# Two expert sets of a mixture-of-experts layer: the wide expert's rounds move earlier in each set, and gathers and spreads move between other work

### Which function is being tuned?

```python
def moe_swiglu(h, w_router, b_router, w_gate, w_up, w_down):
    t = h.reshape(B * S, D)
    probs = jax.nn.softmax((t @ w_router) + b_router, axis=-1)
    top_p, top_i = lax.top_k(probs, TOP_K)                     # TOP_K = 2
    top_p = top_p / jnp.sum(top_p, axis=-1, keepdims=True)
    combine = jnp.sum(one_hot(top_i, N_EXPERTS) * top_p[..., None], axis=1)
    y = jnp.zeros_like(t)
    for e in range(N_EXPERTS):                                 # 8
        y = y + combine[:, e:e + 1] * swiglu(t, w_gate[e], w_up[e], w_down[e])
    return y.reshape(B, S, D)

def swiglu(h, w_gate, w_up, w_down):
    return (jax.nn.silu(h @ w_gate) * (h @ w_up)) @ w_down
```

### What does the change do?

- In both sets the order of units is now a list: the wide rounds are placed after narrow unit 1, 4, 6, 9, 11, 14, 16 of 21 (first set) and 1, 3, 5, 6, 8, 10, 11 of 14 (second set), so the last units of a set are narrow ones. The stream of weights follows the same order. The wide hidden tile gets a second buffer, and `yw` a place of its own.
- Turning and spreading the wide output ("turn", "spread") are now extras between the last narrow units of the set. Behind the last down product only the narrow outputs are spread.
- The second set's gather is split into wide columns ("gather") and narrow columns ("near"), run as extras in the last two places of the first set.
- The first set's gather (`gather_set`) runs between the down chunks of the first expert, two of eight blocks behind each of the chunks 1 to 4.
- Copies of the turned wide output are all made on DVE, where ACT made half of them.

```diff
 SLIM_FROM = [2, 1]
 SLIM_PLACES = [places[first] for places, first in zip(GROUPS, SLIM_FROM)]
 
-Unit = namedtuple("Unit", "member round wide fill fills turn down downs")
+WIDE_AFTER = [[1, 4, 6, 9, 11, 14, 16], [1, 3, 5, 6, 8, 10, 11]]
+BASE = HALF * 3
+
+Unit = namedtuple("Unit", "member round wide fill fills silu turn down downs")
+Extra = namedtuple("Extra", "kind at half fill")
 
 
 def plan_groups():
 
-    fill = turn = down = 0
-    plans = []
-    for places in GROUPS:
-        units = []
-        for r in range(EJ):
-            for i in [1, 0] + list(range(2, len(places))):
+    fill = silu = turn = down = 0
+    plans, extras = [], []
+    for g, places in enumerate(GROUPS):
+        narrow = [(i, r) for r in range(EJ) for i in range(1, len(places))]
+        order = []
+        for count, unit in enumerate(narrow):
+            order += [(0, r) for r, after in enumerate(WIDE_AFTER[g]) if after == count] + [unit]
+        wide_end = order.index((0, EJ - 1)) + 2
+        later = {wide_end + 1: [("turn", st, half) for st in range(TT) for half in range(2)]}
+        for t in range(TT):
+            later[wide_end + 2 + t] = [("spread", t, half) for half in range(2)]
+        if g == 0:
+            later[len(order)] = [("gather", k, 0) for k in range(KT // 2)]
+            later[len(order) + 1] = [("gather", k, 0) for k in range(KT // 2, KT)] + [("near", i, 0) for i in range(KT // 2)]
+        units, more = [], {}
+        for s in range(len(order) + 2):
+            if s < len(order):
+                i, r = order[s]
                 wide = i == 0
-                units.append(Unit(i, r, wide, fill, STEP if wide else 1, turn, down, STEP if wide else 1))
+                units.append(Unit(i, r, wide, fill, STEP if wide else 1, silu, turn, down, STEP if wide else 1))
                 fill += units[-1].fills
+                silu += units[-1].fills
                 down += units[-1].downs
                 turn += 0 if wide else 1
+            more[s] = []
+            for kind, at, half in later.get(s, []):
+                more[s].append(Extra(kind, at, half, fill))
+                fill += 1
         plans.append(units)
-    return plans
-
-
-UNITS = plan_groups()
+        extras.append(more)
+    return plans, extras
+
+
+UNITS, EXTRAS = plan_groups()
+
+def round_ahead(g, s):
+
+    u = UNITS[g][s]
+    return [i for i, v in enumerate(UNITS[g]) if v.member == u.member and v.round == u.round - 1][0]
 
...
+        yw = sb("yw", [P, TT, D])
...
-        ehw = area(STEP * S).rearrange("p (k s) -> p k s", k=STEP)
+        ehw = [area(STEP * S).rearrange("p (k s) -> p k s", k=STEP), scat_sel.rearrange("p (k s) -> p k s", k=STEP)]
...
-        yw = arena[:, 2048 + KT * 448:2048 + KT * 448 + TT * D].rearrange("p (t d) -> p t d", t=TT)
...
-                            if ft == 0 and u.round:
-                                last = [v for v in units if v.wide][u.round - 1]
+                            if ft == 0 and u.round >= 2:
+                                last = [v for v in units if v.wide][u.round - 2]
                                 act.wait_ge(down_full, last.down + last.downs)
-                            act.activation(ehw[:, ft], ps[:, (u.fill + ft) % UB, 0:S], ACT.Silu).then_inc(silued, 1)
+                            act.activation(ehw[u.round % 2][:, ft], ps[:, (u.fill + ft) % UB, 0:S], ACT.Silu).then_inc(silued, 1)
...
-                for st in range(TT):
-                    act.wait_ge(y_turned, 4 * g + 2 * st + 1)
-                    act.activation(yw[:, st, 0:512], ps[:, 2 * st], ACT.Copy).then_inc(yw_act, 1)
...
+            def gather_set(k):
+                pe.wait_ge(group_sel, 1)
+                if k >= UB:
+                    pe.wait_ge(group_x, k - UB + 1)
+                for t in range(TT):
+                    ins = pe.matmul(ps[:, k % UB, 0:BASE + S], xn[:, t, k * P:(k + 1) * P], sel_g[:, t, 0:BASE + S],
+                                    start=(t == 0), stop=(t == TT - 1))
+                ins.then_inc(group_gathered, 1)
+
...
                 for j in range(1, ET // DK):
                     down(j)
+                    if tiles == 1 and j <= KT // 2:
+                        gather_set(2 * j - 2)
+                        gather_set(2 * j - 1)
...
-                def gather(of):
-                    pe.wait_ge(group_sel, of + 1)
-                    if of:
-                        pe.wait_ge(mulled, units[-1].fill + units[-1].fills)
-                    cols = HALF * (len(GROUPS[1]) - 1) + S if of else base + w
-                    for k in range(KT):
-                        if k >= UB:
-                            pe.wait_ge(group_x, KT * of + k - UB + 1)
-                        for t in range(TT):
-                            ins = pe.matmul(ps[:, k % UB, 0:cols], xn[:, t, k * P:(k + 1) * P], sel_g[:, t, 0:cols],
-                                            start=(t == 0), stop=(t == TT - 1))
-                            if k == t == 0:
-                                free_owed(ins)
-                        ins.then_inc(group_gathered, 1)
 
...
-                                                    ehw[:, k, 0:w], start=(k == 0), stop=(k == STEP - 1))
+                                                    ehw[u.round % 2][:, k, 0:w], start=(k == 0), stop=(k == STEP - 1))
...
-                def turn_wide_output():
-                    pe.wait_ge(mulled, units[-1].fill + units[-1].fills)
-                    pe.wait_ge(group_x, KT * 2)
-                    last = [v for v in units if v.wide][-1]
-                    pe.wait_ge(added, last.down + last.downs)
-                    for st in range(tiles):
-                        for dt in range(KT):
-                            b = 2 * st + dt // 4
-                            ins = pe.transpose(ps[:, b, (dt % 4) * P:(dt % 4 + 1) * P],
-                                               ytw[:, dt * S + st * P:dt * S + (st + 1) * P], ident[:])
-                            if st == dt == 0:
+                def extra(x):
+                    b = ps[:, x.fill % UB]
+                    pe.wait_ge(mulled, x.fill - UB + 1)
+                    if x.kind == "turn":
+                        last = [v for v in units if v.wide][-1]
+                        pe.wait_ge(added, last.down + last.downs)
+                        for i in range(4):
+                            dt = 4 * x.half + i
+                            ins = pe.transpose(b[:, i * P:(i + 1) * P], ytw[:, dt * S + x.at * P:dt * S + (x.at + 1) * P], ident[:])
+                            if i == 0:
                                 free_owed(ins)
-                            if dt % 4 == 3:
-                                ins.then_inc(y_turned, 3 if tiles == 1 and dt == KT - 1 else 1)
-
-                def spread_outputs():
+                    elif x.kind == "spread":
+                        pe.wait_ge(mulled, extra_fills(g, "turn")[-1] + 1)
+                        for st in range(tiles):
+                            ins = pe.matmul(b, scat_w[:, st, x.at * P:(x.at + 1) * P], yw[:, st, x.half * 512:(x.half + 1) * 512],
+                                            start=(st == 0), stop=(st == tiles - 1))
+                            if st < tiles - 1:
+                                free_owed(ins)
+                    elif x.kind == "gather":
+                        pe.wait_ge(group_sel, 2)
+                        for t in range(TT):
+                            ins = pe.matmul(b[:, 0:S], xn[:, t, x.at * P:(x.at + 1) * P], sel_g[:, t, BASE:BASE + S],
+                                            start=(t == 0), stop=(t == TT - 1))
+                            if t == 0:
+                                free_owed(ins)
+                    else:
+                        for j in range(2):
+                            k = 2 * x.at + j
+                            for t in range(TT):
+                                ins = pe.matmul(b[:, j * S:j * S + 2 * HALF], xn[:, t, k * P:(k + 1) * P], sel_g[:, t, 0:2 * HALF],
+                                                start=(t == 0), stop=(t == TT - 1))
+                                if j == t == 0:
+                                    free_owed(ins)
+                    ins.then_inc(filled, 1)
+
+                def spread_narrow():
                     pe.wait_ge(added, units[-1].down + units[-1].downs)
                     first_slim = SLIM_FROM[g] - 1 if slim else narrow
-                    for i in range(first_slim):
-                        for t in range(TT):
+                    for t in range(TT):
+                        for i in range(first_slim):
                             for half in range(2):
                                 r = slice(half * HALF, (half + 1) * HALF)
                                 ins = pe.matmul(ps[:, 4 + 2 * t + half], scat_n[r, i, t * P:(t + 1) * P], yn[r, i],
-                                                start=(i == 0), stop=False)
```

(147 more changed lines are left out.)

### What did one profiled run look like?

One profiled execution on the slowest core, in us unless ns is written; L12 is line 12 of the kernel. 1 busy time (PEld: TensorE's weight loads), 2 busy tenths in 40 slices (PEclk: granted clock), 3 DMA queues, 4 the chain that ended last, 5 costly groups with the idle time before them and its releaser, 6 DMA issues.

```text
span 1685.8 us, 21459 instructions
## 1 busy us (share of the span) xinstructions
PE 1496.9 (89%) x9428; PEld 1091.4 (65%) x9428; DVE 460.9 (27%) x954; ACT 153.5 (9%) x380; POOL 37.2 (2%) x83
## 2 busy tenths in 40 slices
PE   4995879999979899968879998898898799888987
PEld 3853468885457677433247785685676498677875
DVE  2667225532046555040021111011111211011113
ACT  1005110000010121021000000000000000000000
POOL 1000000000011100010000000000000000000000
PEclk9997889999989999979989999999999899899999
DMA  9994118959422110819998999999999799999992
GB/s 338 386 392 170 50 50 301 350 181 377 162 99 102 50 51 1 298 51 369 405 337 322 395 393 393 395 393 394 395 393 397 263 344 394 392 395 394 393 396 113
DMA packets 205814, 483.58 MB, mean 287 GB/s; under 512 B 4225, under 2 KB 6682, under 8 KB 205698
## 3 DMA queue, kind: packets, MB, share of 16 engines
q1 hardware_dynamic: 205090, 481.46, 76.4%
q10 hardware_dynamic: 608, 0.47, 0.1%
HBM read 480.86 MB, written 1.05 MB: 286 GB/s over the span
## 4 chain that ended last, share of the span: by engine, by line
PE 66%; DMA 15%; DVE 6%; SPq 5%; issue 5%; ACT 1%; POOL 1%; DVEq 0%; POOLq 0%
PE ps L1094 17%; PE ps L1575 10%; DMA ring<-in_moe_w_gate 9%; PE ps L1081 8%; PE ps L1633 6%; PE ps L1591 4%; DMA ring<-in_moe_w_down 3%; SPq L557 3%; PE ps L1422 3%; PE ps L1139 2%; PE ps L1598 2%; SPq L554 2%; PE ps L1536 1%; PE ps L1643 1%; DMA ring<-in_mod_w 1%
## 5 line engine op out<-in xcount | busy, mean ns | idle before, releaser
L1094 PE MATMUL ps<-hT,ring 128*128 128x256 f32 x1472 | 332.0, 386 | 13.8 <-DVE hT L1895 9.3
L1094 PEld LDWEIGHTS ps<-hT,ring 128*128 128x128 f32 x1472 | 282.5, 193 | 58.7 <-DVE hT L1895 10.2
L1575 PE MATMUL ps<-arena,ring 128*128 128x208 f32 (+1 forms) x1792 | 294.1, 326 | 1.9 <-DMA ring<-in_moe_w_gate 1.9
L1575 PEld LDWEIGHTS ps<-arena,ring 128*128 128x128 f32 x1792 | 291.1, 190 | 4.6 <-DMA ring<-in_moe_w_gate 3.3
L1591 PE MATMUL ps<-ring,arena 128*32 128x256 f32 x1792 | 124.7, 440 | 62.2 <-issue 62.2
L1081 PE MATMUL ps<-ring,arena 128*128 128x512 f32 x368 | 160.8, 599 | 1.5 <-DVE arena L2037 1.5
L1633 PE MATMUL ps<-arena,ring 128*128 128x208 f32 (+1 forms) x896 | 149.3, 327 | 1.4 <-DMA ring<-in_moe_w_down 1.4
L1633 PEld LDWEIGHTS ps<-arena,ring 128*128 128x128 f32 x896 | 145.2, 190 | 2.6 <-DMA ring<-in_moe_w_down 1.9
L1591 PEld LDWEIGHTS ps<-ring,arena 128*32 128x32 f32 x1792 | 67.9, 126 | 118.8 <-issue 92.7
L1081 PEld LDWEIGHTS ps<-ring,arena 128*128 128x128 f32 x368 | 70.4, 192 | 89.3 <-issue 87.4
L1861 DVE SCALAR_TENSOR_TENSOR arena<-ring,cond,arena 128x512 f32<-128x512 f32 x140 | 105.3, 752 | 5.0
(11 more groups left out here) (318 smaller groups left out, 1025.5 us busy)
## 6 DMA issues: line engine op xcount, KB each, us to landing
ring<-in_moe_w_gate SPq DMA_DIRECT2D x56, 2048.0 KB, 19.4
ring<-in_moe_w_up SPq DMA_DIRECT2D x56, 2048.0 KB, 22.0
ring<-in_moe_w_down SPq DMA_DIRECT2D x56, 2048.0 KB, 19.5
ring<-in_mod_w SPq DMA_DIRECT2D x24, 2048.0 KB, 17.1
ring<-in_mlstm_w_in SPq DMA_DIRECT2D x8, 2048.0 KB, 8.7
ring<-in_attn_w_in SPq DMA_DIRECT2D x6, 2048.0 KB, 20.0
ring<-in_ffn_w_gate SPq DMA_DIRECT2D x5, 2048.0 KB, 13.0
ring<-in_ffn_w_up SPq DMA_DIRECT2D x5, 2048.0 KB, 12.3
```

The source lines that it names most:

```text
L1094: ins = pe.matmul(dst, w[:, k, c * P:(c + 1) * P], hT[:, k, :], start=(k == 0), stop=(k == KT - 1))
L1575: ins = pe.matmul(dst, weights_in[:, k, ft * P:(ft + 1) * P], xq[:, k, base:base + w], start=(k == 0), stop=(k == KT - 1))
```

### What were the times without the change?

| | before |
|---|---|
| median of 3 runs | 1687.26 us (1686.99 to 1688.37) |
| profiled execution, its own time | 1687.55 us |
| its span in the trace | 1685.8 us |
| PE busy | 1496.9 us, 89% |
| DVE busy | 460.9 us, 27% |
| ACT busy | 153.5 us, 9% |
| DMA | 483.58 MB, mean 287 GB/s |
| mean granted TensorE clock | 0.946 |

### Faster or slower?

The edit saved 1.3% of the run time.

| | before | after |
|---|---|---|
| median of 4 runs each | 1687.12 us (1685.51 to 1688.37) | 1665.0 us (1663.1 to 1669.77) |
| span of the profiled execution | 1685.8 us | 1662.0 us |
| PE busy | 1496.9 us | 1492.8 us |
| mean granted TensorE clock | 0.946 | 0.95 |

The ratio is 0.9873, with a 95% interval of 0.9855 to 0.9891: 22 us off where 39 were forecast, outside the range of 1640 to 1660 us. Stretches of the changed kernel, the two starved ones among them: windows of the span (busy of PE, PEld, DVE, ACT, POOL, then granted clock, DMA share, GB/s).

The account below looks back on a forecast made before the run. The DMA weight stream at 394 GB/s was taken as the limit, with time lost only where the ring starves and behind the last chunk. Gains of 8 + 19 + 12 = 39 us off 1687 gave 1648 us, range 1640 to 1660.

Parts of the forecast that it names:

- First term: First set's start: with the gather between down chunks waiting for DMA, PE starts 14 us earlier; 8 us gained.
- Second term: Between the sets: PE arrives without wide backlog and the full ring covers spread, branch issue and first narrow step; 19 us gained.
- Third term: Tail behind the last weights: only narrow down, narrow spread and closing chain remain, about 20 us for 32; 12 us gained.
- The rival: Both sets: closer wide rounds make PE the limit and full slots stall the stream, near 1695 us; chance of slower 0.03.

### Why the forecast had the direction right and the size wrong

The forecast: weights stream at 394 GB/s and set the time, so what counts is how long the ring of seven slots starves at the start of the first set and between the sets, and the tail behind the last weights. It summed gains of 8 + 19 + 12 = 39 us to 1648 us. Measured were 22 us, 1665.0 us. In the profiled executions (23.8 us apart) the three gains were 2.5, 11.6 and 8.8 us. Stream lost in a stretch is its length x (1 - rate / 394).

**The main cause of the gain is the earlier place of the wide rounds.** With the old order put back and everything else of the change kept, the kernel took 1686.26 us, a ratio to before of 0.9993 (0.9984 to 1.0003). With the wide rounds early, the last units of a set are narrow, and the stream lost between the sets fell from 18.8 to 7.2 us (40 us at 209 and at 323 GB/s). Before, a wide down product (11.52 us) and, as a block, the wide spread (7.13 us) stood behind the last step of the first set:

```profile
1290.08 11.52 PE L1633 MATMUL ps<-arena,ring 128*128 128x208 f32 x64
...
1324.86 7.13 PE L1703 MATMUL ps<-arena 128*128 128x512 f32 x16
1342.05 5.68 PE L1591 MATMUL ps<-ring,arena 128*32 128x256 f32 x64 [10.05 <-issue]
```

Now no wide down product and only one half of the wide spread (3.70 us) stands there. At the end of the second set the same change of order took the tail from 29.8 to 21.0 us. The early order is also what gives turn and spread a place between narrow units; early order with turn and spread left as a block was not run, so the share of each is not shown.

**First term, 8 us at the first set: measured 2.5.** The step that failed was that down chunks which wait for DMA would hide the gather. They had waits of 0.29, 1.59 and 1.46 us, 3.3 us in all, for 13.1 us of gather (four pieces of 3.27 us, 448 columns wide where the old gather had 400). The down chunks ended 9 us later (849.3 instead of 840.5 us). Another 1.7 us went to the first narrow step, which took 8.8 instead of 7.0 us: behind the idle 10.39 us at the branch PE's granted clock was 0.50 (1.2 GHz) for 3.4 us. Before, it was the gather that ran first at 0.50. So the first set's wide step began 3.4 us earlier instead of 14. With the gather put back as one block the kernel took 1667.25 us, 2 us more, inside the scatter of the runs.

The second fault in this term is the size of what the wide step costs. The forecast named it and left 5 us for it; behind the first free slot 8.0 us were lost (875 to 905 us at 289 GB/s), about as many as before (8.2). The wide step runs 22.67 us and gives one slot back after 12 and the next after 23 us, just when the queue is empty. With three narrow units ahead of it the loss of the whole stretch was 2.3 us instead of 10.7.

**Second term, 19 us between the sets: measured 11.6.** The step that failed was that the full ring would cover the change of sets. The stream of the seven chunks ran dry from about 1331 us on, but PE freed no slot until 1334.14 us. In a row, with two narrow down products between them, lay the gather in the last places of the first set (3 x 3.7 us), the narrow spread of 6 us, 12.05 us of issue at the branch and 5.45 us of the first step:

```profile
1304.04 3.73 PE L1717 MATMUL ps<-hT,arena 128*128 128x128 f32 x32
...
1312.16 4.06 PE L1746 MATMUL ps<-arena 32*128 32x256 f32 x32
1328.27 5.45 PE L1619 MATMUL ps<-ring,arena 128*32 128x256 f32 x64 [12.05 <-issue]
...
1334.58 19.26 PE L1603 MATMUL ps<-arena,ring 128*128 128x176 f32 x128
```

That cost 3.1 us of stream. Then the first wide step of 19.26 us starved the queue a second time, 4.1 us (1345 to 1365 us at 313 GB/s), which the forecast put at nothing; it had been 4.0 us before. Each part was shown by itself. With the 7.4 us of wide gather moved up two places the first slot came free 4.9 us earlier and the loss was 3.7 us (1660.64 us in all). With three narrow units ahead of the first wide round nothing was lost behind 1330 us, and 4.3 us ahead of it. The latter, in both sets, gave 1652.77 us, a ratio of 0.9797 (0.978 to 0.9813), 12 us below the change as made.

**Third term, 12 us of tail: measured 8.8.** Two sizes were off: the tail before was 29.8 us where the forecast took 32, and the tail after was 21.0 us where it took 20. The step that failed is that only a narrow down product, the narrow spread and the closing chain remain behind the last weights. Those three add up to 18 us (1.93 + 4.06 + 12), so the 20 came near 21.0 in part by luck. In the second set the wide output is turned beside the last step, and both spreads of 3.70 us stand behind it, one ahead of each of the last two narrow down products. With them left out the tail, from the landing of the last weights at 1648.20 us to the end at 1665.3 us, was 17.1 us. The end of the stream before was also taken 3 us too early (1653 for 1656 us); over its last 6 us the rate falls from 360 to 33 GB/s, and a rate held at 394 would have ended it near 1653.

**The rival hardly came true.** Closer wide rounds were to make PE the limit and bring the time near 1695 us, a figure that the forecast did not add up. PE was busy 253 of 260 us in the first set, with a granted clock of 0.99, and the stream held 394 GB/s; in the 80 us from 1180 on it fell to 389 GB/s, which is 1.0 us.

**The wait at the branch.** Each set begins with a stretch in which PE waits for nothing that the profile shows: 10.25 and 10.05 us before, 10.39 and 12.05 us after. Between the sets it was 12.1 us in all five kernels with early wide rounds and 9.3 to 10.1 us in the two with the old order, so the changed kernel frees its first slot of the second set some 2 us later than with the old wait. In the profiled execution of the kernel without the second set's wide spread 3.67 us more followed ten matmuls later, and 6.6 us more of stream were lost there. The Trainium skill, "Runtime: NRT & Kernel Launch", section "Instruction fetch mechanics", says that a taken branch to a target outside the instruction window forces a fetch of that page ahead of execution. The trace agrees in place: the wait stands at the choice of a set's code, and between 1316.2 and 1328.3 us three packets of 16 KB passed on the DMA queue that the profile calls "instruction", where the 437 us of the first set's code behind 873 us had 25. The label "issue" alone proves nothing, since waits of up to 6.5 us inside a set carry it too, at steps that begin with a wait for a chunk. That the fetch is the cause was not isolated.

### What carries over to other kernels?

With a stream through a ring, a change of stage costs only what exceeds the ring's lead, so add up everything between the last slot freed and the next, waits for issue too. Then look at what follows: let the first steps behind the gap be the ones that free slots often. The change here shortened the gaps and left the 12 us lost to the first wide steps as they were. Work is hidden in a wait only up to the wait's own length: sum the holes in the trace before filling them (3.3 us of holes were given 13 us of gather). And when an edit moves the total the wrong way, compare stage by stage; the part that was tested may have moved as expected.

### What was not expected of the hardware?

- A wait can appear far from an edit: in the profiled execution of the kernel that leaves out work at the end of the second set, a second wait of 3.67 us stood at that set's start, so the span grew by 3.3 us where 4 to 5 us less were expected. One trace does not show whether the program or the execution brought it.
- The stream does not end at full rate: over the last 6 us it falls from 360 to 33 GB/s, so the last bytes land about 3 us later than a rate of 394 GB/s to the end would have them.
